# Router products that take the second token tile before its division by std, tokens on partitions, and two more weight units loaded ahead

## The chip, the cores and the metric

One core of a Trainium2 chip runs the whole program. The metric is the device time of one execution in microseconds (us), the median of several runs. The core has a matrix engine (PE; its weight loads are listed as PEld), a vector engine (DVE), a scalar engine (ACT), a general engine (POOL) and a queue that issues DMAs (SP). They run side by side and wait for each other by semaphores. PE reads its operands from SBUF and writes to eight PSUM banks of 128 partitions by 512 floats.

## The reference

The model has two layers over 256 tokens of 1024 features. Layer 0 mixes tokens with multi-head latent attention, layer 1 with an mLSTM. Behind each mixer stands a mixture of experts (MoE). After each of the four sublayers comes `x = LayerNorm(alpha * x + sublayer(x))`. The MoE is, for each token:

```
scores = sigmoid(x @ router_w)                      # 16 experts in 4 groups
sel    = scores + router_b                          # the two best of each group, the best group
gate   = the two scores of the chosen experts, divided by their sum
y     += gate[e] * ((silu(x @ w_gate[e]) * (x @ w_up[e])) @ w_down[e])
```

and the LayerNorm ahead of it is `(x - mean) * rsqrt(var + eps) * g + b`. All is float32. The weights of one MoE layer are 96 MiB and the kernel streams them from HBM once.

## The kernel before

**Tokens and tiles.** The 256 tokens are two tiles (t = 0, 1) of 128 tokens on partitions: `x_tok[:, t, 1024]`. The router and the experts want features on partitions, so PE transposes `x_tok` in pieces of 128 by 128 (`turn_x`, L1541, L1548), four of them in one PSUM bank (one "half"), and ACT (`turned_x`, L657, L662) or DVE (`turned_x`, L955, L958) copies a half to `xT`.

**LayerNorm ahead of the router** (`layer_norm`, L904; n = 0 and n = 2). DVE adds `alpha * x` to the mixer's output in PSUM (L923) and takes statistics (L927, L929) half by half. It then makes the centred half times gain (L934), takes the reciprocal of ACT's square root (`rstd_root`, L651; L940) and makes `x_tok` as that times rstd plus bias (L943). Each of the two L943 raises `ln_done`.

**Router** (`moe` of PE, L1564). PE transposes tile 0, starts the MoE's output sums of tile 0 with `alpha * x_tok` (`start_sum`, L1577, L1579, two products of 512 columns each as fp32 takes two passes), multiplies the router's weights (stationary, 16 columns) with `xT` of tile 0 (`logits`, L1569, L1573; eight products of 128 columns, again in two passes), and does the same for tile 1 once all of it has been copied (`x_turned`, L1553). The logits have experts on partitions. ACT takes their sigmoid (L750). PE turns that so that tokens are on partitions (L1592), DVE copies it and adds the router's bias (L1087, L1088). DVE then ranks the experts (`ranks`, L1092, from L1098 on), makes the mask (L1123), and PE counts the places of the tokens in each expert with products of the mask (L1600 to L1604). Between the turned scores and the mask PE starts one more sum and makes 14 products that nobody reads (`unread`, L1559, L1562). DVE makes slot numbers from the places (L1148, L1153) and one-hot tiles from them (L1134). With these PE gathers the tokens of four experts (L1612) from two parts of `x_tok`: `x_hi`, rounded by ACT (`leading_part`, L739, L741), and `x_lo`, the rest, by POOL (L599).

**Experts.** Eight pairs of experts follow, in a loop of four pairs on each engine (PE: L1695). Each pair uses 12 weight units of 1 MiB: eight for gate and up (L1655), four for down (L1686). The gated outputs are added to the sums by one-hot products (L1628). The units lie in a ring of 16 slots: 12 in `ring`, four at the end of `arena`.

**SP's order.** SP issues every load in program order, each behind its own wait. For a layer's MoE (`moe`, L441) it loads the first 16 units as their places come free, then the gain and bias of the next LayerNorm into `ln_gb` (`next_ln`, L436), reads how many extra rounds the routing needs (none with these inputs), and then refills: unit n is loaded when PE has used unit n - 16 (L451 to L463). Behind layer 0 come the units of the mLSTM (L494 to L499), the first ten gated by the MoE's last units.

**Behind the experts of layer 0.** ACT waits for the sums (L782), copies the leading part of the mLSTM's first weights (`first_part(0)`, L784, L678), takes the statistics of tile 1 (L788 to L802) while DVE works on tile 0, and copies the turned tile 0. POOL makes the low parts of the first three half units (L628), DVE waits for the third before it clears the pads (L1234, L1235), and ACT's first copy of the mLSTM (L822) waits for the pads.

## Time and profile before

| | us |
|---|---|
| median of 3 runs | 778.68 (778.26 to 779.73) |
| the profiled execution | 780.3 |
| its span, first to last instruction | 778.6 |
| PE busy | 737.8 (95%) |
| DVE busy | 321.7 (41%) |
| ACT busy | 201.3 (26%) |
| POOL busy | 59.7 (8%) |
| mean granted PE clock, as a share of full speed | 0.99 |

The durations below come from the one profiled execution. A line of the timeline tells when an instruction or a run of alike instructions started, how long it took, its engine and line in the kernel, and what it wrote and read. PE's records overlap, as its products are pipelined; the distance between starts is what one costs. The chain of waits is followed back from the last instruction to what released each step, so its pieces don't overlap.

### The profile page before, as it was taken

To read this page: it belongs to the slowest core of one execution; us is meant where nothing else is said; L and a number is where in the kernel's file an instruction comes from. 1 tells how busy PE (TensorE), PEld (TensorE's weight loads), DVE (VectorE), ACT (ScalarE), POOL (GpSimd) and SP (SyncE) were. 2 spreads that over 40 slices of the span, in tenths; PEclk is the share of its full clock that TensorE was granted. 3 is DMA by queue.
4 is the path that set the end of the run, shared out by engine and by line. 5 is a ranking of instruction groups with operands and counts; after the bars stand their busy time and mean duration, and the time that the engine had idled before them with its cause. 6 is when DMAs were issued, how large, how long until landed. Compare 5 with 4: busy or idle time off the path is not lost.

```text
span 778.6 us, 10432 instructions
## 1 busy us (share of the span) xinstructions
PE 737.8 (95%) x3912; PEld 437.2 (56%) x3912; DVE 321.7 (41%) x665; ACT 201.3 (26%) x359; POOL 59.7 (8%) x111
## 2 busy tenths in 40 slices
PE   7889989999999999999999999979999999999984
PEld 6757454444334443389998997757544344434431
DVE  5635262221122111278884778866421122112215
ACT  4324021010011000176554655342210011001103
POOL 2040020000000000042320000001100000000000
PEclk9999999999999999999999999999999999999998
DMA  8947556999999999994333432059699999999992
GB/s 330 415 176 320 216 216 252 423 420 420 421 422 421 423 420 422 423 420 186 109 109 109 163 109 109 0 222 385 263 423 420 420 421 421 421 422 421 422 422 95
DMA packets 35592, 245.87 MB, mean 316 GB/s; under 512 B 4320, under 2 KB 5088, under 8 KB 7008
## 3 DMA queue, kind: packets, MB, share of 16 engines
q1 hardware_dynamic: 35552, 245.36, 77.4%
q8 instruction: 23, 0.38, 0.2%
q14 instruction: 17, 0.14, 0.0%
HBM read 244.29 MB, written 1.05 MB: 315 GB/s over the span
## 4 chain that ended last, share of the span: by engine, by line
PE 71%; DVE 8%; SPq 8%; DMA 7%; ACT 3%; issue 2%; DVEq 0%; ACTq 0%
PE bank L1655 20%; PE bank L1686 11%; SPq L457 7%; DMA ring<-in_moe 7%; PE bank L1612 4%; PE bank L1485 4%; PE bank L1628 3%; PE bank L1714 3%; PE bank L1715 3%; PE bank L1716 3%; PE bank L1473 2%; PE bank L1853 2%; PE bank L1854 2%; PE bank L1855 2%; DVE w_lo L1232 1%
## 5 line engine op out<-in xcount | busy, mean ns | idle before, releaser
L1194 DVE TENSOR_TENSOR arena<-arena,bank 128x512 f32<-128x512 f32 x16 | 11.0, 687 | 220.1 <-ACT arena L766 220.1
L1655 PE MATMUL bank<-ring,x_tok 128*64 128x512 f32 x384 | 85.9, 596 | 3.8 <-DMA ring<-in_moe 3.8
L1686 PE MATMUL bank<-ring,arena 128*64 128x512 f32 x384 | 85.0, 595 | 0.0
L1655 PE MATMUL bank<-ring,xT 128*64 128x512 f32 x384 | 84.0, 593 | 0.6 <-issue 0.6
L1716 PE MATMUL bank<-xT_r,w_lo 128*128 128x256 f32 x248 | 70.5, 284 | 0.0
L766 ACT ACTIVATE arena<-bank 128x512 f32<-128x512 f32 x16 | 9.6, 597 | 228.1 <-PE bank L1655 228.1
L1655 PEld LDWEIGHTS bank<-ring,x_tok 128*64 128x64 f32 x384 | 26.5, 137 | 59.2 <-issue 50.0
L1655 PEld LDWEIGHTS bank<-ring,xT 128*64 128x64 f32 x384 | 27.5, 137 | 54.0 <-issue 53.7
L1686 PEld LDWEIGHTS bank<-ring,arena 128*64 128x64 f32 x384 | 26.5, 137 | 49.6 <-issue 48.0
L1714 PE MATMUL bank<-xT_r,w_hi 128*128 128x256 f32 x168 | 49.9, 297 | 0.0
L1715 PE MATMUL bank<-w_hi 128*128 128x256 f32 x168 | 48.2, 287 | 0.0
L1716 PEld LDWEIGHTS bank<-xT_r,w_lo 128*128 128x128 f32 x248 | 47.9, 193 | 0.0
L1232 DVE TENSOR_TENSOR w_lo<-ring,w_hi 128x1024 fp32r<-128x1024 f32 x30 | 40.1, 1347 | 15.4 <-ACT w_hi L678 15.3
L1205 DVE TENSOR_SCALAR ye_hi<-bank,arena 128x512 fp32r<-128x512 f32 x16 | 12.0, 751 | 68.7 <-PE bank L1686 68.7
L774 ACT ACTIVATE arena<-bank,arena 128x512 f32<-128x512 f32 x16 | 11.0, 687 | 103.1 <-PE bank L1686 103.1
L1612 PE MATMUL bank<-one_hot,x_hi 128*128 128x256 f32 x160 | 34.9, 300 | 2.8 <-DVE one_hot L1134 2.8
L678 ACT CAST w_hi<-ring 128x1024 fp32r<-128x1024 f32 x32 | 33.1, 1046 | 5.0 <-PE bank L1855 4.1
L1714 PEld LDWEIGHTS bank<-xT_r,w_hi 128*128 128x128 f32 x168 | 33.0, 196 | 0.5 <-issue 0.5
L1715 PEld LDWEIGHTS bank<-w_hi 128*128 128x128 f32 x168 | 33.0, 196 | 0.2 <-issue 0.2
L605 POOL TENSOR_TENSOR arena<-one_hot,arena 128x256 f32<-128x256 f32 x16 | 9.8, 617 | 301.4 <-PE bank L1664 285.4
L1628 PE MATMUL bank<-ye_hi,one_of_slot 128*128 128x512 f32 x68 | 30.6, 449 | 1.7 <-DVE ye_lo L1214 1.7
L1612 PE MATMUL bank<-one_hot,x_lo 128*128 128x256 f32 x160 | 32.0, 282 | 0.0
(317 smaller groups left out, 1271.2 us busy)
## 6 DMA issues: line engine op xcount, KB each, us to landing
ring<-in_moe SPq DMA_DIRECT2D x144, 1024.0 KB, 17.2
arena<-in_moe SPq DMA_DIRECT2D x48, 1024.0 KB, 20.6
ring<-in_mlstm SPq DMA_DIRECT2D x24, 1024.0 KB, 4.9
ring<-in_mla_o SPq DMA_DIRECT2D x1, 4096.0 KB, 26.6
ln_gb<-in_ln SPq DMA_DIRECT2D x4, 1024.0 KB, 13.4
ring<-in_mla_ukv SPq DMA_DIRECT2D x1, 2048.0 KB, 15.8
ring<-in_mla_in SPq DMA_DIRECT2D x3, 576.0 KB, 8.0
ring<-in_mla_uq SPq DMA_DIRECT2D x1, 1536.0 KB, 11.4
```

What stands on the lines that cost most here:

```text
L457: sp.dma_start(slot(n % MOE_RING), a["moe"][layer, bass.ds(pair, 1), n % PAIR_UNITS] .rearrange("a p n -> (a p) n")).then_inc(sem(LANDED[l ...
L678: nc.scalar.copy(hi, landed).then_inc(sem("w_hi"), 1)
L1232: V.tensor_tensor(lo, landed, hi.bitcast(F32), ALU.subtract).then_inc(sem("w_lo"), 1)
L1473: last = mm(out_bank[:, b * S:(b + 1) * S], w[:, k, col:col + P], rhs[:, k], start=(k == 0), stop=(k == RC - 1))
L1485: last = mm(bank[LN.mla[t][half]][:, :], A.oT[:, h, t * P:(t + 1) * P], wo[:, half, h], start=(h == 0), stop=(h == HEADS - 1))
L1612: last = mm(bank[b][:, j * S:(j + 1) * S], (E.x_hi, E.x_lo)[part][:, t, ds], E.oh[:, t].rearrange("p e s -> p (e s)"), start=(i == 0), sto ...
L1628: last = mm(bank[LN.moe[t][half]][:, :], E.one_of_slot[:, t], part[:, half], start=False, stop=False, skip_group_check=True)
L1655: last = mm(bank[4 + m][side[e], :], xg[:, k, side[e]], w[:, m, e], start=(k == 0), stop=(k == DC - 1), skip_group_check=True)
L1686: last = mm(bank[5 - half][side[e], :], E.hT[:, f, side[e]], w[:, ff, e], start=(f == 0), stop=(f == FC - 1), skip_group_check=True)
L1714: mm(out_bank[:, 0:S], hi[:, k], xT_hi[:, k], start=(k == 0), stop=False, skip_group_check=True)
L1715: mm(out_bank[:, 0:S], hi[:, k], xT_lo[:, k], start=False, stop=False, skip_group_check=True)
L1716: last = mm(out_bank[:, 0:S], lo[:, k], xT_hi[:, k], start=False, stop=(k == DC - 1), skip_group_check=True)
```

## The change

It has four parts.

1. The router's products have `xT` as the stationary and `router_w` as the moving operand, so the logits come out with tokens on partitions, in one bank per tile. The sigmoid writes to `E.sc` directly; the turning of the scores and the copy fall away.
2. Of tile 1 PE transposes the centred tile times gain (`LN_NORM[n]`, written by L934), not `x_tok`. DVE multiplies the product with rstd and adds the logits of the bias `b @ router_w`, for both layers made once: POOL multiplies and adds them up over eight chunks, PE sums over partitions with a product of ones.
3. The two parts of `x_tok` of tile 1 are made by halves, `x_lo` of it on DVE instead of POOL. All four sums start behind the router's products, and the 14 unread products fall away.
4. Units 16 and 17 of each MoE layer are loaded to two more places (`once`): the one a free part of `arena`, the other `ln_gb`, whose next content then is loaded behind the last refill. The ring's slots shift by two, and PE's first turn of four pairs stands ahead of the loop. ACT's `first_part(0)` goes from ahead of the last LayerNorm of layer 0 to behind it.

```
 PE, router
-                turn_x(2 * layer, 0)
-                start_sum(0, 0)
-                start_sum(0, 1)
-                logits(0)
-                turn_x(2 * layer, 1)
-                logits(1).then_inc(sem("logits"), 1)
-                start_sum(1, 0)
-                pe.wait_ge(sem("scores_T"), layer + 1)
                 for t in range(TC):
-                    last = nc.tensor.transpose(bank[SCORES_BANK][:, t * EXPERTS:(t + 1) * EXPERTS],
-                                               E.scT[0:EXPERTS, t * P:(t + 1) * P], ident[0:EXPERTS, 0:EXPERTS])
-                last.then_inc(sem("scores"), 1)
-                start_sum(1, 1)
-                pe.wait_ge(sem("x_hi"), layer * TC + 1)
-                unread(14, bank[5])
+                n = 2 * layer
+                turn_x(n, 0)
+                pe.wait_ge(sem("xT_by_act"), XT_BY_ACT[n] + 1)
+                logits(0, 0)
+                pe.wait_ge(sem("router_by_dve"), ROUTER_STEPS * layer + 1)
+                turn_half(n, 1, 0, LN_NORM[n])
+                pe.wait_ge(sem("xT_by_act"), XT_BY_ACT[n] + 2)
+                logits(0, 1).then_inc(sem("scores"), 1)
+                pe.wait_ge(sem("router_by_dve"), ROUTER_STEPS * layer + 2)
+                turn_half(n, 1, 1, LN_NORM[n])
+                pe.wait_ge(sem("xT_by_act"), XT_BY_ACT[n] + 3)
+                logits(1, 0)
+                pe.wait_ge(sem("xT_by_dve"), XT_BY_DVE[n] + 1)
+                logits(1, 1).then_inc(sem("scores"), 1)
+                pe.wait_ge(sem("ln_done"), n * LN_STEPS + 2 * TC)
+                for t in range(TC):
+                    for half in range(2):
+                        if t and not half:
+                            pe.wait_ge(sem("scores_by_act"), (layer + 1) * TC)
+                        start_sum(t, half)
...
+                def logits(t, half):
+                    for k in range(4 * half, 4 * half + 4):
+                        last = mm(bank[SCORES_BANK[layer][t]][:, 0:EXPERTS], xT[:, k, t * P:(t + 1) * P],
+                                  router_w[:, k, :], start=(k == 0), stop=(k == DC - 1), skip_group_check=True)
 PE, behind the first part of the attention's output
+                    if t == half == 0:
+                        pe.wait_ge(sem("consts"), 1 + 2)
+                        mm(bank[B_LOGITS_BANK][:, 0:2 * EXPERTS], ones[:, :],
+                           b_sum[:, :, :].rearrange("p a e -> p (a e)"), start=True, stop=True
+                           ).then_inc(sem("scores"), 1)
 DVE
+                for half in range(2):
+                    hs = slice(half * 512, half * 512 + 512)
+                    dve.wait_ge(sem("x_hi"), layer * X_PARTS + 1 + half + 1)
+                    V.tensor_tensor(E.x_lo[:, 1, hs], x_tok[:, 1, hs], E.x_hi[:, 1, hs].bitcast(F32), ALU.subtract
+                                    ).then_inc(sem("x_lo"), 1)
+                dve.wait_ge(sem("scores"), layer * TC + 1 + TC)
+                V.scalar_tensor_tensor(out=E.sc[:, 1], in0=bank[SCORES_BANK[layer][1]][:, 0:EXPERTS],
+                                       scalar=rstd[:, 1:2], in1=b_logits[:, layer], op0=ALU.mult, op1=ALU.add
+                                       ).then_inc(sem("router_by_dve"), 1)
+                dve.wait_ge(sem("scores_by_act"), (layer + 1) * TC)
+                own.did(V.tensor_tensor(E.sel, E.sc, router_b[:, :].unsqueeze(1).broadcast_to([P, TC, EXPERTS]),
 ACT
+                act.wait_ge(sem("ln_done"), 2 * layer * LN_STEPS + 2)
+                nc.scalar.copy(E.x_hi[:, 0], x_tok[:, 0]).then_inc(sem("x_hi"), 1)
+                turned_x(2 * layer, 0)
+                rstd_root(2 * layer, 1)
+                turned_x(2 * layer, 1)
+                for half in range(2):
+                    hs = slice(half * 512, half * 512 + 512)
+                    act.wait_ge(sem("ln_done"), 2 * layer * LN_STEPS + 2 + half + 1)
+                    nc.scalar.copy(E.x_hi[:, 1, hs], x_tok[:, 1, hs]).then_inc(sem("x_hi"), 1)
+                act.wait_ge(sem("scores"), layer * TC + 1 + 1)
+                nc.scalar.activation(E.sc[:, 0], bank[SCORES_BANK[layer][0]][:, 0:EXPERTS], ACT.Sigmoid
+                                     ).then_inc(sem("scores_by_act"), 1)
+                act.wait_ge(sem("router_by_dve"), ROUTER_STEPS * (layer + 1))
+                nc.scalar.activation(E.sc[:, 1], E.sc[:, 1], ACT.Sigmoid).then_inc(sem("scores_by_act"), 1)
...
                 act.wait_ge(sem(s + "added"), TC)
-                if layer == 0:
-                    first_part(0)
...
             moe(0)
+            first_part(0)
             first_part(1)
 SP
-                next_ln(2 * layer + 1)
+                sp.wait_ge(sem("ln_done"), LN_STEPS * (2 * layer + 1))
+                sp.wait_ge(sem("xT_made"), LN_STEPS * (2 * layer + 1))
+                for i in range(ONCE):
+                    n = MOE_RING + i
+                    load(once(i), a["moe"][layer, n // PAIR_UNITS, n % PAIR_UNITS], "once_landed")
                 sp.wait_ge(sem(f"moe{layer}_rounds"), 1)
                 extra = extra_pairs(sp, layer)
+                first_refill = MOE_RING + ONCE
+                for at in range(MOE_RING):
+                    n = first_refill + at
+                    sp.wait_ge(sem(f"moe{layer}_used"), at + 1)
+                    load(slot(at), a["moe"][layer, n // PAIR_UNITS, n % PAIR_UNITS], LANDED[layer].format(at))
...
-                refill(extra + (PAIRS - PAIRS_PER_TURN), turn_units - MOE_RING)
+                refill(extra + (PAIRS - PAIRS_PER_TURN), turn_units - first_refill - MOE_RING)
+                next_ln(2 * layer + 1)
 PE, experts
-                with pe.Fori(0, extra + PAIRS, PAIRS_PER_TURN) as first:
+                for c in range(PAIRS_PER_TURN):
+                    expert_pair(0, c, True)
+                with pe.Fori(PAIRS_PER_TURN, extra + PAIRS, PAIRS_PER_TURN) as first:
                     for c in range(PAIRS_PER_TURN):
-                        expert_pair(first, c)
+                        expert_pair(first, c, False)
```

## Rows read from the trace of the kernel before

**Rows 1.** The page, part 2: what DMA moved, in 40 slices.

```profile
GB/s 330 415 176 320 216 216 252 423 420 420 421 422 421 423 420 422 423 420 186 109 109 109 163 109 109 0 222 385 263 423 420 420 421 421 421 422 421 422 422 95
```

**Rows 2.** Chain of waits, layer 0's router: start us, us, engine, tile, line.

```profile
101.01 0.70 DVE arena L923
...
107.83 1.91 PE bank L1573 x16
109.74 1.05 PE bank L1579 x2
...
112.07 3.20 PE bank L1562 x14
...
115.43 0.20 DVE arena L1148
```

**Rows 3.** Timeline, layer 0's router: start us, us, engine, line, operation, tiles, forms.

```profile
102.71 1.41 DVE L934 SCALAR_TENSOR_TENSOR arena<-arena,mean_var,ln_gb 128x512 f32<-128x512 f32 x2
...
104.23 1.42 DVE L943 SCALAR_TENSOR_TENSOR x_tok<-arena,rstd,ln_gb 128x512 f32<-128x512 f32 x2
...
106.99 0.69 DVE L958 COPY xT<-bank 128x512 f32<-128x512 f32 x1 [1.25 <-PE bank L1548]
...
108.10 1.28 ACT L750 ACT_TABLE_LOAD   x1
...
111.38 0.29 DVE L1098 TENSOR_TENSOR arena<-arena 128x128 f32<-128x128 f32 x1
...
114.12 0.19 DVE L1123 SCALAR_TENSOR_TENSOR arena<-arena 128x32 bf16<-128x32 f32 x1
```

**Rows 4.** Timeline, layer 1's router.

```profile
541.70 1.41 DVE L943 SCALAR_TENSOR_TENSOR x_tok<-arena,rstd,ln_gb 128x512 f32<-128x512 f32 x2
...
544.05 0.69 DVE L958 COPY xT<-bank 128x512 f32<-128x512 f32 x1 [0.84 <-PE bank L1548]
...
552.52 0.19 DVE L1148 SCALAR_TENSOR_TENSOR arena<-bank,arena 128x32 f32<-128x32 f32 x1 [0.71 <-PE bank L1604]
```

**Rows 5.** Chain of waits, mLSTM: six one-column fp32 products, 128 columns loaded for each.

```profile
455.09 0.56 PE bank L1823 x6
```

**Rows 6.** Timeline of PE, and its first pair in the chain: expert pairs.

```profile
120.84 13.88 PE bank L1655 x64
...
301.38 7.09 PE L1655 MATMUL bank<-ring,x_tok 128*64 128x512 f32 x32
...
316.11 1.94 PE L1655 MATMUL bank<-ring,x_tok 128*64 128x512 f32 x8 [0.45 <-DMA ring<-in_moe]
...
321.66 7.09 PE L1686 MATMUL bank<-arena 128*64 128x512 f32 x32
...
738.42 7.09 PE L1655 MATMUL bank<-ring,x_tok 128*64 128x512 f32 x32
...
753.30 1.94 PE L1655 MATMUL bank<-ring,x_tok 128*64 128x512 f32 x8 [0.46 <-DMA ring<-in_moe]
```

**Rows 7.** Timeline of ACT, DVE and POOL, end of layer 0.

```profile
331.96 1.05 ACT L678 CAST w_hi<-ring 128x1024 fp32r<-128x1024 f32 x1 [0.97 <-PE bank L1628]
...
334.59 2.12 DVE L943 SCALAR_TENSOR_TENSOR x_tok<-arena,rstd,ln_gb 128x512 f32<-128x512 f32 x2
...
339.08 2.82 POOL L628 TENSOR_TENSOR w_lo<-ring,w_hi 128x1024 fp32r<-128x1024 f32 x1 [3.57 <-ACT w_hi L678]
342.00 2.40 POOL L628 TENSOR_TENSOR w_lo<-ring,w_hi_tail 128x1024 fp32r<-128x1024 f32 x1
...
344.47 0.07 DVE L1235 MEMSET arena<- 128x12 f32 x1 [2.44 <-POOL w_lo L628]
...
345.11 0.38 ACT L822 COPY arena<-bank 128x256 f32<-128x256 f32 x1 [3.19 <-PE bank L1731]
```

**Rows 8.** Busy time by stretch: window, us; PE, PEld, DVE, ACT, POOL; PEclk, DMA share, GB/s.

```profile
104.00:108.00 4.00, 3.11 (x26) 2.51 (x27) 2.40 (x11) 1.44 (x2) 0.00 (x0) 1.00 1.01 424
...
442.50:444.80 2.30, 2.30 (x14) 2.03 (x13) 0.86 (x1) 2.19 (x3) 0.00 (x0) 1.00 0.45 100
444.80:448.40 3.60, 3.60 (x19) 3.60 (x19) 3.56 (x12) 2.71 (x6) 0.00 (x0) 0.53 0.55 230
```

More of the change, by code:

```diff
@@ L89 @@
 COL_INVF = COL_SKIP + IC
-COLS = COL_INVF + 1
+COL_LNB = COL_INVF + 1
+COLS = COL_LNB + 2 * DC
 class Steps:
@@ L397, in m_weights, with once @@
             return ring[:, at:at + D], hi, w_lo[:, at:at + D]
+        def once(n):
+            return arena[:, E.once_at:E.once_at + UNIT] if n == 0 else ln_gb[:, :, :].rearrange("p a d -> p (a d)")
         def slot(u):
@@ L592, in _ @@
                                     ).then_inc(sem("gate_w_made"), 1)
+            pool.wait_ge(sem("tables_in"), 32)
+            for layer in range(2):
+                b = cols[:, COL_LNB + layer * DC:COL_LNB + (layer + 1) * DC]
+                own.did(nc.gpsimd.tensor_tensor(b_parts[:, :, :], router_w[:, :, :],
+                                                b.unsqueeze(2).broadcast_to([P, DC, EXPERTS]), ALU.mult))
+                own.settle()
+                for n in (4, 2):
+                    add(b_parts[:, 0:n], b_parts[:, 0:n], b_parts[:, n:2 * n])
+                    own.settle()
+                nc.gpsimd.tensor_tensor(b_sum[:, layer], b_parts[:, 0], b_parts[:, 1], ALU.add
+                                        ).then_inc(sem("consts"), 1)
+                pool.wait_ge(sem("consts"), 1 + layer + 1)
             def moe(layer):
                 s = f"moe{layer}_"
-                for t in range(TC):
-                    pool.wait_ge(sem("x_hi"), layer * TC + t + 1)
-                    nc.gpsimd.tensor_tensor(E.x_lo[:, t], x_tok[:, t], E.x_hi[:, t].bitcast(F32), ALU.subtract
-                                            ).then_inc(sem("x_lo"), 1)
+                pool.wait_ge(sem("x_hi"), layer * X_PARTS + 1)
+                nc.gpsimd.tensor_tensor(E.x_lo[:, 0], x_tok[:, 0], E.x_hi[:, 0].bitcast(F32), ALU.subtract
+                                        ).then_inc(sem("x_lo"), 1)
                 def gates_of(g, side):
@@ L933, in layer_norm @@
                 for half, hs in enumerate(halves):
-                    own.did(V.scalar_tensor_tensor(out=r[:, hs], in0=src[half], scalar=mean_var[:, t, 0:1],
-                                                   in1=ln_gb[:, 0, hs], op0=ALU.subtract, op1=ALU.mult))
+                    last = V.scalar_tensor_tensor(out=r[:, hs], in0=src[half], scalar=mean_var[:, t, 0:1],
+                                                  in1=ln_gb[:, 0, hs], op0=ALU.subtract, op1=ALU.mult)
+                    if n % 2 == 0 and t:
+                        last.then_inc(sem("router_by_dve"), 1)
+                    else:
+                        own.did(last)
+                if n % 2 == 0 and t:
+                    dve.wait_ge(sem("router_by_dve"), ROUTER_STEPS * (n // 2) + 2)
                 finish(n, t, x, r, halves)
@@ L1539, in _, with turn_half @@
                     last.then_inc(sem("y_ready"), 1)
+                    if t == half == 0:
[3 more added lines that the diff above has]
+                           ).then_inc(sem("scores"), 1)
+            def turn_half(n, t, half, src):
+                for k in range(4):
+                    d = half * 512 + k * P
+                    last = nc.tensor.transpose(bank[TURN_BANKS[n][t] + half][:, k * P:k * P + P], src[:, t, d:d + P],
+                                               ident[:, :])
+                last.then_inc(sem("xT_made"), 1)
             def turn_x(n, t):
@@ L1544, in turn_x @@
                     pe.wait_ge(sem("xT_by_act"), XT_BY_ACT[n] + 2)
[L1545 to L1557 removed]
+                for half in range(2):
+                    pe.wait_ge(sem("ln_done"), n * LN_STEPS + 2 * t + half + 1)
+                    turn_half(n, t, half, x_tok)
             def unread(count, out_bank):
@@ L1567, in moe @@
                     pe.wait_ge(sem("small_in"), 16 * 6)
-                def logits(t):
-                    x_turned(2 * layer, t)
-                    for k in range(DC):
-                        last = mm(bank[LOGITS_BANK[layer]][0:EXPERTS, t * P:(t + 1) * P], router_w[:, k, :],
-                                  xT[:, k, t * P:(t + 1) * P], start=(k == 0), stop=(k == DC - 1))
+                def logits(t, half):
+                    for k in range(4 * half, 4 * half + 4):
+                        last = mm(bank[SCORES_BANK[layer][t]][:, 0:EXPERTS], xT[:, k, t * P:(t + 1) * P],
+                                  router_w[:, k, :], start=(k == 0), stop=(k == DC - 1), skip_group_check=True)
                     return last
@@ L1614, in gather @@
                     last.then_inc(sem(s + "gathered"), 1)
-                pe.wait_ge(sem("x_lo"), (layer + 1) * TC)
+                pe.wait_ge(sem("x_lo"), (layer + 1) * X_PARTS)
                 pe.wait_ge(sem(s + "oh"), 2)
@@ L1934 @@
         columns(get("mlstm_conv_b")[0]), columns(get("mlstm_g_out")[0]), columns(get("mlstm_skip")[0]),
-        np.tile(inv_freq, P // HALF)[:, None]], 1)
+        np.tile(inv_freq, P // HALF)[:, None],
+        *[columns(get("ln_b").reshape(4, D)[2 * layer]) for layer in range(2)]], 1)
     arrays["ln"] = np.stack([get("ln_g"), get("ln_b")], 2).reshape(4, 2, D)
```

63 lines of the change are left out of this document (27 added, 36 removed).

## The prediction

> **What bounds the kernel now.** I read the page first (one core, 778.6 us span, a program of 95% PE), then the chain of waits for the two stretches where an MoE layer's router runs and for the end of its expert pairs, then the timeline of PE, ACT, DVE and POOL in those stretches. The whole has three kinds of time. (1) The expert pairs: 64 up products of a pair take 13.88 us, back to back [rows 6]. DMA runs at 421 GB/s from about 136 us to 350 us [rows 1], so a unit of 1.049 MB takes 2.49 us; a pair of 12 units needs 29.9 us, while PE takes 25.7 for a pair: 120.84 to 328.75, less 2.79 of waits (below), is 205.1 for eight, the last four slot products not counted [rows 6]. The 16 units loaded ahead cover that until the eighth pair, where PE waits for weights four times. (2) The router, from the last y product (101.0) to the first one-hot tile: DVE, ACT and PE take turns in one chain. (3) The mLSTM, PE-bound but for its first microseconds.
>
> **Router, layer 0.** Before: after y at 101.01 DVE makes variance, centred and scaled tile (L934, 102.71, 0.71 per half), applies std and bias (L943, 104.23), PE transposes half 1 only at 105.86, the DVE copy of the last half ends 107.69, and all 16 router products of tile 1 stand behind it, to 109.74 [rows 2, 3]. Then come the sigmoid, two transposes, a copy and the bias: the ranks start at 111.38, the mask is ready at 114.31. But PE reaches the place products only at 115.3, since the second pair of sums and 14 unread products (3.20 us) stand ahead of them [rows 2]: DVE goes on at 115.43.
>
> After, in the same coordinates:
> - y products are followed by one new 32-column product pair, 0.1 us each by the 0.093 of a 128-column load with one column (0.56 for six, [rows 5]): +0.2 on the path of layer 0 alone, rounded to 0.25 with its issue. POOL makes its operand in some ten small steps after 51 us, under 5 us in all, and y's first part ends near 80: hidden.
> - Tile 0's router products don't wait for rstd's ACT step any more: the ACT copies follow the transposes, about 101.6 to 102.7.
> - A half of router products is 8 instructions with 128-column fp32 loads and 16 columns. No row has this form; bounds 0.093 [rows 5] and 0.12 (1.91/16, L1573, [rows 2]); I take 0.1, 0.8 per half, with 0.7 to 1.0 as ends.
> - Centred halves are there at 103.41 and 104.12, not 104.94 and 105.65 [rows 3]. PE: transposes to 104.1, products (0,1) to 104.9, transposes to 105.45, products (1,0) to 106.25. DVE's own last copy is late next: it stands behind L943 and memsets, so it goes at 105.77 to 106.47 instead of 106.99. Products (1,1) end at 107.4.
> - DVE now takes the second tile's x_lo from POOL: 2 x 0.7 = 1.4 us, to 107.87. So DVE, not PE, is what the score waits for: 0.18 for scale and bias, then ACT's sigmoid of 0.3. The table load (1.28) [rows 3] moves to about 106.35 and ends at 107.65, hidden with 0.5 to spare. Ranks start at 108.7, 2.7 earlier; with the same 2.93 of DVE steps the mask is ready at 111.65.
> - PE: four sums of 1.05 [rows 2] from 107.4 end at 111.6, almost exactly then. The unread products are gone. Five place products and the hand-over took 115.30 to 115.43 and would have followed the mask by about 0.45; DVE goes on at 112.1, against 115.43: 3.3, less the 0.25 = **3.1 us**. The ends: 2.5, if a half of products takes 1.0 and PE's sums so end at 112.2, and 3.3 with the new product pair hidden.
>
> **Router, layer 1.** The same steps; DVE's L943 ends 543.11 and its last copy, at 544.05, can go at 543.25 [rows 4]: 0.8 earlier instead of 1.2. x_lo ends 545.35, ranks 546.25, mask 549.2, sums 549.1, next DVE step 549.6 against 552.52 [rows 4]: **2.9 us**, ends 2.3 and 3.2.
>
> **Two more units.** Last pair of layer 0: 301.38 to 318.05 is 16.67 for products that take 13.88: 2.79 lost. Layer 1: 738.42 to 755.24, 2.94 lost [rows 6]. The units 16 and 17 go in the stretch before the first pair, where DMA is idle (GB/s 252 in the slice of 117 to 136, [rows 1]); all transfers after that land 2 x 2.49 = 4.98 earlier relative to PE. That exceeds both waits, so they go wholly: **2.8 + 2.9 = 5.7 us**, not 10. What is late next: unit 95, landing near 326.0 before, is 321.0 after, needed at about 324.2. From unit 34 on the gate is two units later in the transfers' order than before (unit n still waits for n-16). The tightest is unit 36, the 19th transfer after the first at 122.97: it may go when the first down unit of the second pair is used, about 165.9, and DMA comes to it at 167.8. DMA doesn't run dry. LayerNorm's gain and bias (1 MB) moves behind the last refill and lands near 323.5. L934 needs it: that runs for 1.5 us ahead of L943's 334.59 [rows 7], so from 333.1, less the 2.8 won: 330.3. The first mLSTM unit lands at 326 and is needed after 334. Both are hidden.
>
> The peeled PE turn replaces one backward branch by a loop entry; before, the branch cost 0.33 of PE idle. I count 0, bounds -0.3 and +0.3.
>
> **End of layer 0.** first_part(0) moves from ahead of ACT's LayerNorm sums (331.96, 1.05) to behind them and two copies. ACT's rstd and so DVE's L915 come 0.7 earlier, also because DVE's L943 (2.12 for two halves that take 1.42 elsewhere) no longer runs beside POOL [rows 7, 3]. But POOL makes the first three low parts in a row, and now all three come after this point. First_part(0) runs at 337.4, POOL waits until DVE's L943 ends at 338.98, then 2.3 + 2.4 + 2.4: the third ends at 346.1, not 344.4 [rows 7]. DVE's pads (344.47) wait for the third, and ACT's first mLSTM copy (345.11) waits for the pads: it goes at 346.3. The chain of waits goes through ACT and DVE from there to 355.96, PE has only 0.54 idle in it. So **1.2 us lost**; bounds: 0.75 gained, if PE alone decided, and 1.6 lost.
>
> The Trainium skill, GPSIMD Engine Reference, Specifications, has POOL share its SBUF interfaces with VectorE when DVE has two SBUF inputs; The 2.12 beside POOL against 1.42 alone agrees. By that rule the loss is the 1.2 above; without it, it would be 0.9.
>
> **Sum.** 3.1 + 2.9 + 5.7 - 1.2 = 10.5. The profiled execution took 780.3 (span 778.6 and 1.7 around it): 769.8. The median of the runs is 1.6 lower: 778.7 - 10.5 = **768.2 us**.
>
> **Rivals.**
> A. PE's clock falls in the router. The stretch from 101.2 to 107.4 keeps only transposes and 16-column products, and 14 dense unread products go. For: at 442.5 PE ran 2.3 us of 4-row products and was then granted 0.53 for 3.6 us, 1.2 GHz instead of 2.4 [rows 8], 1.8 us lost. Against: the router before, with PE busy for 3.11 of 4 us and with short gaps, kept 1.00 [rows 8]. The sums then end 1.8 late, or the gathers do; nothing has slack. 1.8 in each layer: 771.8; in one, 770.0.
> The Trainium skill, TensorE: Matmul & The Clock Gate, Part 1, says that the throttled state is the default and activity releases it: by it this rival is the natural danger of taking the unread products out. The 442.5 row shows that PE busy by the record isn't enough.
> B. The late low parts cost nothing, since ACT has other slack: 768.2 - 1.9 = 766.3.
> C. The prefetch doesn't do what it says: its units still queue with the first refills (layer 1 has five units and these two from 538 on, done at 556.8 by 2.49 each, first refill 557.2). Then 5.7 shrinks; none of it: 773.9.
> D. Slower: the gain-and-bias load. It is one broadcast behind 16 queued units, and DVE can't start L934 without it. It is computed to land 6.8 us before its use in either layer. Each us beyond that is lost fully, twice. To eat 10.5 it must land 12 us later than computed; say 13: 780.6. For it: it is issued last of all and has no other way in. Against: at 421 GB/s its bytes take 2.5 us, as any unit's.
>
> **Chances.** Forecast 0.58; A 0.17; B 0.10; C 0.09 (part or whole); D 0.04; rest 0.02. All but D and a part of the rest are faster by over 0.2% (1.6 us, about what a measurement of this kernel can tell): faster 0.94, same 0.02, slower 0.04. The range takes in B, both falls of A, and the sizes of the router's unknowns: 765.5 to 773.
>
> **What would show it.** L1148's counterpart on DVE at 112.3 instead of 115.43 in layer 0, and at 552.52 - (3.1 + 2.8 - 1.2 + 2.9) = 544.9 in layer 1. No wait for ring<-in_moe in the eighth pair. The sums ending within 0.3 of the mask. ACT's first mLSTM copy waiting for DVE's pads. Granted clock 1.00 from 101 to 125. The forecast is wrong if PE's clock halves, if L1655 still waits for DMA, or if L934 of the MoE LayerNorm waits for ln_gb.

## The result and the profile after

| | before | changed |
|---|---|---|
| median of 12 runs, us | 778.47 (776.78 to 782.23) | 775.34 (770.99 to 777.24) |
| the profiled execution, us | 780.3 | 776.62 |
| its span | 778.6 | 774.9 |
| PE busy | 737.8 | 738.4 |
| mean granted PE clock | 0.990 | 0.976 |

The ratio is 0.9946, 95% interval 0.9932 to 0.9961: the change makes the kernel 0.5% faster, 3.1 us by the medians, where 10.5 were forecast. The time lies above the range given, 765.5 to 773.

The chain of waits cuts both spans at the same events, so the difference can be laid out. Each stretch runs from the instruction named to the next one named.

| stretch, from | before | after | difference | forecast |
|---|---|---|---|---|
| start, to DVE's first step behind y | 101.01 | 102.88 | +1.87 | +0.25 |
| router of layer 0, to the first expert product | 19.83 | 18.53 | -1.30 | -3.3 |
| eight pairs, to ACT behind the last down products | 207.95 | 204.87 | -3.08 | -2.8 |
| end of layer 0, to PE's L1769 (L1831 after) | 27.17 | 28.37 | +1.20 | +1.2 |
| mLSTM, to DVE's first step behind it | 176.26 | 177.73 | +1.47 | 0 |
| router of layer 1, to the first expert product | 25.71 | 25.10 | -0.61 | -2.9 |
| eight pairs | 208.07 | 204.85 | -3.22 | -2.9 |
| tail | 12.6 | 12.57 | 0 | 0 |
| sum | 778.6 | 774.9 | -3.7 | -10.5 |

The pairs gave a little more than forecast, the move in the end of layer 0 cost what was forecast, and the two routers gave 4.3 us less. The page of the changed kernel, parts 1 and 2, beside [rows 1]:

```profile
PE 738.4 (95%) x3882; PEld 441.0 (57%) x3882; DVE 324.2 (42%) x670; ACT 202.3 (26%) x363; POOL 57.6 (7%) x117
...
PEclk9999989999999999999999999999899999999998
...
GB/s 319 418 207 303 217 260 233 423 421 420 421 422 419 422 421 421 421 421 186 118 109 75 168 122 126 0 155 395 336 419 420 422 420 419 422 421 420 422 420 115
```

PE is busier by 0.6 us although 28 unread products and the turned scores are gone, so some of its products took longer. The chain of waits of the changed kernel (start us, us, engine, tile, line) answers to [rows 2]:

```profile
102.88 0.70 DVE arena L957
...
105.38 0.66 PE bank L1600 x4
106.03 0.80 PE bank L1625 x8
106.83 0.74 PE bank L1600 x4
107.57 3.23 PE bank L1625 x16
110.80 5.06 PE bank L1631 x8
...
116.00 0.20 DVE arena L1198
...
117.36 4.06 PE bank L1668 x32
```

The first eight instructions with 16 columns take 0.80, 0.1 each, as forecast. The next sixteen take 3.23, twice that each, and eight instructions of the sums (two to a sum) 5.06 instead of the 4.2 that four sums of 1.05 would take. The chain runs through PE here, not through DVE's ranks. Why they are longer stands in the busy time by stretch (window, us; PE, PEld, DVE, ACT, POOL; PEclk, DMA share, GB/s), against the 1.00 of [rows 8]:

```profile
105.00:107.00 2.00, 1.64 (x16) 1.62 (x16) 1.93 (x5) 0.59 (x1) 0.00 (x0) 0.98 1.05 442
107.00:110.00 3.00, 3.00 (x17) 3.00 (x15) 2.53 (x10) 2.71 (x4) 0.00 (x0) 0.50 0.99 418
110.00:113.00 3.00, 3.00 (x7) 1.79 (x8) 1.64 (x7) 0.22 (x1) 0.00 (x0) 0.50 1.02 431
113.00:115.00 2.00, 2.00 (x5) 0.88 (x4) 1.73 (x10) 0.00 (x0) 0.00 (x0) 0.81 1.04 438
...
546.00:549.00 3.00, 3.00 (x5) 1.37 (x5) 2.30 (x11) 0.22 (x1) 0.00 (x0) 0.50 0.99 412
```

From 107 to 113 the granted clock is 0.50, 1.2 GHz instead of 2.4, while PE's busy time is the whole of each window. The same happens in layer 1. The timeline of the changed kernel shows that everything beside PE was ready, against [rows 3] and, for the last three lines, [rows 7]:

```profile
110.91 0.23 DVE L1134 SCALAR_TENSOR_TENSOR arena<-bank,rstd,b_parts 128x16 f32<-128x16 f32 x1 [1.37 <-PE bank L1625]
...
114.39 0.19 DVE L1173 SCALAR_TENSOR_TENSOR arena<-arena 128x32 bf16<-128x32 f32 x1
...
332.07 1.42 DVE L983 SCALAR_TENSOR_TENSOR x_tok<-arena,rstd,ln_gb 128x512 f32<-128x512 f32 x2
...
343.40 0.07 DVE L1285 MEMSET arena<- 128x12 f32 x1 [4.68 <-POOL w_lo L661]
343.57 0.37 ACT L856 COPY arena<-bank 128x256 f32<-128x256 f32 x1 [4.93 <-DVE arena L1285]
```

DVE waited 1.37 us for the slow products of the last half, and the mask (114.58) was ready 1.3 us ahead of the end of the sums (115.85). Counted from DVE's first step behind y, its step behind the place products (L1148 before, L1198 now) was forecast at 11.1 and came at 13.1.

### The profile page after: what moved, and what is told of

Read it like the earlier page. It is cut to its first block, busy times and chain, and to the rows that moved or that the text cites. A ratio compares the mean times of both kernels' runs of the same rounds, so it can differ in the third digit from the quotient of the medians.

```text
span 774.9 us, 10255 instructions
## 1 busy us (share of the span) xinstructions
PE 738.4 (95%) x3882; PEld 441.0 (57%) x3882; DVE 324.2 (42%) x670; ACT 202.3 (26%) x363; POOL 57.6 (7%) x117
## 3 DMA queue, kind: packets, MB, share of 16 engines
HBM read 244.30 MB, written 1.05 MB: 317 GB/s over the span
## 4 chain that ended last, share of the span: by engine, by line
PE 86%; DVE 7%; ACT 3%; issue 1%; POOL 1%; DMA 1%; SPq 0%; DVEq 0%; ACTq 0%
PE bank L1715 29%; PE bank L1746 14%; PE bank L1668 5%; PE bank L1684 5%; PE bank L1535 4%; PE bank L1776 3%; PE bank L1778 3%; PE bank L1777 3%; PE bank L1523 2%; PE bank L1915 2%; PE bank L1916 2%; PE bank L1917 2%; PE bank L1483 1%; PE bank L1631 1%; DVE w_lo L1282 1%
## 5 line engine op out<-in xcount | busy, mean ns | idle before, releaser
L1715 PE MATMUL bank<-ring,x_tok 128*64 128x512 f32 x448 | 97.9, 594 | 0.0
L1715 PE MATMUL bank<-ring,xT 128*64 128x512 f32 x320 | 70.6, 593 | 0.0
L1715 PEld LDWEIGHTS bank<-ring,x_tok 128*64 128x64 f32 x448 | 31.5, 137 | 62.3 <-issue 59.4
L1715 PEld LDWEIGHTS bank<-ring,xT 128*64 128x64 f32 x320 | 22.9, 137 | 44.2 <-issue 43.5
L1715 PE MATMUL bank<-arena,xT 128*64 128x512 f32 x176 | 39.0, 594 | 0.1
## 6 DMA issues: line engine op xcount, KB each, us to landing
ln_gb<-in_ln SPq DMA_DIRECT2D x4, 1024.0 KB, 28.8
```

What stands on the lines that cost most here:

```text
L1715: last = mm(bank[4 + m][side[e], :], xg[:, k, side[e]], w[:, m, e], start=(k == 0), stop=(k == DC - 1), skip_group_check=True)
```

## The experiments

The theory after the result was: the router's loss is PE's clock (rival A), because the router now keeps PE on 16-column products and transposes. Its rivals: the four sums are simply too much work ahead of the place products, whatever the clock; the moved first_part or the prefetch disturbs the router; the unread products were all that had held the clock. Each ratio below is to the kernel before as it was timed alongside, with its 95% interval.

### The parts of the change by themselves

**The prefetch alone**: the kernel before with the two once places, SP's new order, the peeled turn and the late gain-and-bias load.

```
...
+                    load(once(i), a["moe"][layer, n // PAIR_UNITS, n % PAIR_UNITS], "once_landed")
...
+                refill(extra + (PAIRS - PAIRS_PER_TURN), turn_units - first_refill - MOE_RING)
+                next_ln(2 * layer + 1)
...
```

> The kernel before with the two extra units, the peeled turn and the late gain-and-bias load alone; router and first_part(0) as before. Theory 1 (the prefetch paid in full in the changed kernel: 3.08 and 3.22 us between the first up product and the end of the eighth pair; what was missed lies in the router's clock): 5.7 to 6.3 us faster than before, some 772.5, no wait for ring<-in_moe in the eighth pair, PE clock 1.00 in both routers. Theory 2 (the expert pairs shrank for another reason, or the late gain-and-bias load costs elsewhere): under 3 us faster.

Measured: 772.8 us against 779.25, 0.9913 (0.9891 to 0.9934), 6.5 us. The router takes 19.85 and 25.71 us, as before, and the two stretches of eight pairs take 204.95 and 204.97, 6.1 us less together. (Its mLSTM, which the edit doesn't touch, was 2.6 us shorter than in the profiled execution before, and its start 1.2 longer, both by falls of the clock that come and go.) The ratio is no higher than the 0.9946 of the whole change, so the rest of the change added nothing to the prefetch. No pair waits for weights. In the table of groups, the idle time ahead of the products that had waited in the kernel before (first line) is gone in the changed kernel:

```profile
L1655 PE MATMUL bank<-ring,x_tok 128*64 128x512 f32 x384 | 85.9, 596 | 3.8 <-DMA ring<-in_moe 3.8
...
L1715 PE MATMUL bank<-ring,x_tok 128*64 128x512 f32 x448 | 97.9, 594 | 0.0
L1746 PE MATMUL bank<-ring,arena 128*64 128x512 f32 x384 | 85.7, 595 | 0.0
```

**Everything but the prefetch**: `ONCE = 2` becomes `ONCE = 0`.

> The changed kernel with no extra unit (the count set to 0): new router and moved first_part(0) alone. Theory 1: the clock falls to half in both routers; the router gives 1.3 and 0.6 us, the end of layer 0 takes 1.2, the clock lottery some more, so within 1.5 us of before, on either side (777 to 780), and four waits for weights are back in the eighth pair. Theory 2 (the router is worth its forecast 6 us and the prefetch little): 4 to 5 us faster.

Measured: 780.2 us against 779.25, 1.001 (0.999 to 1.0029). The router's rewrite and the move together show no gain: the gain of the change is the prefetch's. In the profile the chain has the waits for weights back, and the clock falls to 0.50 again in the routers (0.68 over 107 to 110, 0.75 over 110 to 113). In layer 0 the fall came only behind the products, in the sums, and the router took 17.37 us.

**first_part(0) back in its old place**, the rest as changed.

```
                 act.wait_ge(sem(s + "added"), TC)
+                if layer == 0:
+                    first_part(0)
...
             moe(0)
-            first_part(0)
```

> The changed kernel with first_part(0) back ahead of ACT's LayerNorm sums, one line moved. Theory 1 (three low parts on POOL in a row, 7.50 us in the chain, hold up the pads, and PE idles long enough for its clock to fall near 354): 1.2 us less by the chain and up to 1.5 more where the clock no longer falls: 1.2 to 2.7 faster than the changed kernel, 772.6 to 774.1; POOL's w_lo no longer in the chain, clock 1.00 in 350 to 360. Theory 2 (ACT's LayerNorm sums come 1 us later, which takes all of it back): the same as the changed kernel within 0.5.

Measured: 771.95 us against 779.25, 0.9905 (0.9883 to 0.9928). From DVE's ye_lo to PE's first mLSTM product behind the pads the profile has 25.97 us; the kernel before has 25.98 (329.98 to 355.96). So the move is the cause of the 1.2 us. POOL's `w_lo` is out of the chain, and the clock is 1.00 from 350 to 360. The median is lower than the expected 772.6 to 774.1. The clock in layer 0's router fell all the same (0.50 from 107 to 113), so the move is not what lowers it there.

**The sums of tile 0 earlier**, between the transposes of tile 0 and its products, as before the change.

```
                 turn_x(n, 0)
+                start_sum(0, 0)
+                start_sum(0, 1)
...
                     for half in range(2):
+                        if t == 0:
+                            continue
```

> The changed kernel with the two sums of tile 0 (2.1 us of dense 512-column products) back between tile 0's transposes and its router products; nothing added or left out. Theory 1 (clock): dense work every few us keeps the clock at 1.00 through both routers; 16 products of tile 1 end at about 110.1 instead of 110.8 and place products start at 114.2 instead of 115.85: 1.5 us per router, 3 us in all, 772.3. Theory 2 (the 16-column products are slow by their weight loads and not by the clock): the router products come 1.5 us later and nothing is won: 775 to 777, with the clock 1.00 or not.

Measured: 773.02 us against 779.25, 0.9921 (0.9897 to 0.9946). The interval overlaps that of the changed kernel (0.9932 to 0.9961). Chain of waits of this kernel:

```profile
101.87 1.72 PE bank L1631 x4
...
106.15 2.68 PE bank L1625 x16
...
109.56 3.75 PE bank L1631 x4
```

Four sum instructions, a half of the sums, take 3.75 at 0.50; the same four took 1.72 at full clock, ahead of the products. Only the two sums of tile 1 stand behind the products and they still end last. Dense work ahead of the narrow products did not hold the clock. The routers take 17.85 and 23.73 us, 0.7 and 1.4 less than in the changed kernel, so the place of the sums matters somewhat; the rival "too many sums, whatever the clock" fails, since half as many still end last at 0.50. The time came near the 772.3 of the first theory, but not by its mechanism, a clock of 1.00.

**Both edits**, first_part(0) back and the sums early.

> fp_back and sums_early together, products 16 columns wide as in the changed kernel. The narrow twin of wide_sums_fp. Theory 1: the clock falls in both routers as it did in sums_early, 770 to 771.5, 2 us above wide_sums_fp. Theory 2: the same as wide_sums_fp within 0.5.

Measured: 770.58 us against 780.54, 0.9868 (0.9836 to 0.99). The clock still fell, from 107 to 118 in layer 0, so that the 32 gathers took 5.59 instead of 4.07; the router of layer 0 took 18.86 us and that of layer 1 26.25, more than the 25.71 before the change.

### The width of the products alone

The test of the theory changes nothing but the number of moving columns: the same eight products of a half, with the same stationary and the same results in the first 16 columns, but the router's weights repeated eight times by a stride of zero, 128 columns. PE has more to do, so any theory without the clock expects it to be slower.

```
...
-    last = mm(bank[SCORES_BANK[layer][t]][:, 0:EXPERTS], xT[:, k, t * P:(t + 1) * P],
-              router_w[:, k, :], start=(k == 0), stop=(k == DC - 1), skip_group_check=True)
+    last = mm(bank[SCORES_BANK[layer][t]][:, 0:P], xT[:, k, t * P:(t + 1) * P],
+              router_w[:, k, :].unsqueeze(1).broadcast_to([P, P // EXPERTS, EXPERTS]),
+              start=(k == 0), stop=(k == DC - 1), skip_group_check=True)
```

**Wide, with first_part(0) back**:

> The kernel fp_back with every router product made 128 columns wide: the 16 columns of router_w stand eight times in the moving operand, the scores use the first 16. The same number of products and loads, eight times the columns. Theory 1 (the clock falls since 16-column products keep PE's array almost empty): the clock stays at 1.00 in both routers; products take 0.12 instead of 0.10 each at full clock and instead of 0.20 at half, the four sums 4.2 instead of 5.1 to 6.4 in the chain; from the y products' end to the first expert product some 17.0 us in layer 0 and 23 in layer 1, 1.5 to 2 us per router won: 768 to 769. Theory 2 (the clock falls by the gaps between PE's instructions, not by their width): the clock falls as before and the wider products cost 0.3 to 0.6 us more: 772 to 773.

Measured: 768.94 us against 780.54, 0.9857 (0.9829 to 0.9885); the narrow kernel with the same move undone stood at 0.9905 (0.9883 to 0.9928). Chain of waits of the wide kernel, layer 0 and layer 1:

```profile
102.52 0.70 DVE arena L958
...
108.03 1.17 PE bank L1626 x8
...
113.79 0.77 DVE one_hot L1185 x2
...
114.70 4.07 PE bank L1669 x32
118.77 9.59 PE bank L1716 x43
...
542.74 5.57 PE bank L1669 x32
```

Now the chain of layer 0 goes through DVE's ranks and the mask, not through PE. The router takes 16.25 us (102.52 to 118.77), 2.3 less than in the changed kernel and 3.6 less than before. The sums take 3.60 in the timeline, below; those of the changed kernel took 5.22 in the same view:

```profile
109.03 3.60 PE L1632 MATMUL bank<-x_tok,alpha_ident 128*128 128x512 f32 x8
...
114.70 0.48 PE L1669 MATMUL bank<-one_hot,x_hi 128*128 128x256 f32 x2 [1.39 <-DVE one_hot L1185]
```

But PE now idles ahead of the gathers, 0.40 us for the mask and then 1.39 for the one-hot tile. The pauses are the same in both layers; in layer 1 the clock falls in the gathers, 5.57 for 32 that take 4.07, and in layer 0 it doesn't. What decides between them stays open. The busy time by stretch of the same kernel:

```profile
542.00:543.00 1.00, 0.26 (x2) 0.29 (x3) 0.96 (x7) 0.00 (x0) 0.00 (x0) 1.00 1.01 426
543.00:544.00 1.00, 1.00 (x7) 1.00 (x7) 0.86 (x6) 0.00 (x0) 0.00 (x0) 0.50 0.99 418
```

**Wide, sums early, first_part(0) back**:

> wide_fp with the two sums of tile 0 between tile 0's transposes and its router products. Theory 1: the clock is 1.00 as in wide_fp; the sums delay tile 1's products by 1.5 us, which the two remaining sums behind them give back in part: within 0.7 of wide_fp, 768 to 769.5. If wide_fp's clock falls and this one's doesn't, the width alone wasn't enough. Theory 2 (gaps): the clock falls here too and the time is that of sums_early less the 1 to 2.5 of first_part(0), 771.

Measured: 769.94 us against 780.54, 0.9867 (0.984 to 0.99). The products kept 1.00, but with fewer sums behind them PE idles longer, 1.15 us for the mask and then 1.39 for the one-hot tile, and the clock falls in the gathers of both layers (5.55 and 5.51 us). Its narrow twin is the kernel with both edits above (0.9868). Busy time by stretch in layer 0, the narrow twin first:

```profile
105.00:107.00 2.00, 2.00 (x22) 2.00 (x20) 1.70 (x9) 1.70 (x4) 0.00 (x0) 1.00 1.05 442
107.00:110.00 3.00, 2.26 (x12) 2.00 (x13) 2.31 (x7) 1.61 (x3) 0.00 (x0) 0.65 1.02 431
...
105.00:107.00 2.00, 2.00 (x20) 2.00 (x19) 1.57 (x10) 1.34 (x3) 0.00 (x0) 1.00 1.05 442
107.00:110.00 3.00, 2.26 (x17) 1.92 (x16) 2.56 (x6) 1.97 (x4) 0.00 (x0) 1.00 1.03 434
```

PE is busy for the same 2.00 and 2.26 us in both; only the narrow one loses the clock there. The time of the whole doesn't tell them apart, much as the second theory for the narrow twin had it: the wide one loses in its gathers part of what it saves before (routers 18.22 and 23.95 us against 18.86 and 26.25).

**The wide router without the prefetch** (`ONCE = 0` in the wide kernel):

> wide_fp without the two extra units (count 0): the new router at its full clock and first_part(0) in its old place, so the router alone. Theory 1 (forecast steps of the router were right but for the clock): from the y products' end to the first expert product 16.3 us in layer 0 (19.83 before) and 22.3 to 24 in layer 1 (25.71), 5.5 to 7 us faster than the kernel before. Waits for weights return in the eighth pair. Theory 2 (the router's gain can't be had on top of a DMA-bound ending, since the first refill starts with the first product and the last unit sets the end): under 3 us faster.

Measured: 774.92 us against 779.55, 0.9942 (0.9921 to 0.9962), 4.6 us, where the narrow router without the prefetch (and with the move) gave none. That lies between the two theories. Its chain still has a fall in the gathers of both layers, which puts its routers at 17.73 and 23.98 us, and the waits for weights:

```profile
112.71 5.56 PE bank L1669 x32
...
288.19 25.85 DMA ring<-in_moe
...
547.23 5.56 PE bank L1669 x32
...
720.88 26.57 DMA ring<-in_moe
```

The gains of the two parts add up: 0.9942 times 0.9913 is 0.9856, and the wide kernel, which has both, stands at 0.9857. So the router's gain is not lost on top of the waits for weights.

### What the unread products did

**The kernel before without its 14 unread products** in each layer.

```
-                unread(14, bank[5])
```

> The kernel before without its 14 unread products per router; nothing else. Theory 1 (what PE's clock needs is dense products in the router): the router's 128-column products and early sums keep the clock up to the mask, but with 3.2 us less dense work it may fall for the gathers or the first expert products: at 1.00 it is 0.9 us faster per router (place products at 114.4 instead of 115.3), 777; where it falls, 1.8 us per router slower, 780 to 781. Theory 2 (the unread products did nothing but delay the place products): 1.8 us faster, clock 1.00 in both routers.

Measured: 783.35 us against 780.54, 1.0034 (1.0016 to 1.0052): taking work away from PE makes the kernel slower. Its routers take 21.64 us instead of 19.83 and 26.98 instead of 25.71, together 3.1 more, and the median is 2.8 higher, more than either theory had. Chain of waits, then busy time by stretch:

```profile
116.06 0.77 DVE one_hot L1134 x2
...
116.97 6.54 PE bank L1611 x32
```

```profile
113.00:115.00 2.00, 0.00 (x0) 0.00 (x0) 1.73 (x10) 0.00 (x0) 0.00 (x0) 1.00 0.22 90
115.00:118.00 3.00, 1.30 (x10) 1.26 (x11) 2.72 (x16) 0.00 (x0) 0.00 (x0) 0.63 0.03 5
118.00:121.00 3.00, 3.00 (x16) 3.00 (x16) 1.25 (x6) 0.24 (x1) 1.19 (x2) 0.50 0.00 0
```

Its narrow stretch, 104 to 113, keeps 1.00: here the products are 128 columns wide (16 by 128 results) and the clock falls only behind the pause. So the clock was lost in a router in two separate places: at narrow products, and behind a pause ahead of the gathers. The unread products had covered the second; the change removed them and added the first.

**The wide kernel with five unread products** ahead of the gathers.

```
+                pe.wait_ge(sem("x_hi"), layer * X_PARTS + 1)
+                unread(5, bank[5])
```

> wide_fp with 5 unread dense products (1.15 us) between the place products and the gathers, where PE waits 1.39 us for DVE's one-hot tile. Theory 1 (too little dense work in the 3 us ahead of the gathers): clock 1.00 through layer 1's gathers, which took 5.57 us instead of 4.06; 1.5 us faster where the clock fell, nothing lost where not: 767.5 to 768.9. Theory 2 (the fall in layer 1 comes from the stretch further back): the clock falls again and the time is wide_fp's.

Measured: 766.3 us against 779.55, 0.9828 (0.9803 to 0.9852), the fastest of all. The granted clock is 1.00 in every window of both routers, gathers take 4.07 in both layers, the routers 16.23 and 22.50 us. Its interval overlaps that of the wide kernel without them; the 1.5 us of layer 1's gathers in the profile is what shows the gain. Of the wide routers without the five products, five of six lost the clock in their gathers; with them, here and in the last kernel below, none of four.

**The changed kernel once more**, timed beside the kernel with five unread products:

> The changed kernel once more, beside the two above on one chip. Theory 1: its clock falls to half in both routers again, from before the last router products to the sums' end (some 7 us in layer 0, 5 to 6 in layer 1), and its time is 5.5 to 7 above wide_fill: 774 to 776. The falls elsewhere (24 to 28, 354 to 362) come and go between executions. Theory 2 (the falls in the routers come and go too): at least one router at 1.00 and about 2 us less.

Measured: 773.94 us against 779.55, 0.9928 (0.9906 to 0.995). The routers take 18.52 and 26.43 us, so the loss repeats, with the fall starting a little earlier in layer 0 (0.60 over 105 to 107) and ahead of tile 1's transposes in layer 1. The end of layer 0 takes 28.35, and the clock falls behind it again.

**The changed kernel, wide and filled, first_part(0) where the change has it.** This is the change with the clock held in its routers; besides the width it has the five unread products.

> The changed kernel, first_part(0) moved as in the change, with 128-column router products and the 5 unread products ahead of the gathers: the change with its router at full clock and nothing else different. Theory 1 (the forecast's sum of 10.5 us was right but for the clock in the router, 4 to 5 us): the clock is 1.00 in both routers, and the time is 1.2 us above wide_fill by the chain through POOL and up to 2.5 above it where the clock falls near 354: 767.5 to 769, some 5.5 us below the changed kernel, beside the forecast of 768.2. Theory 2 (with the router faster something else turns up that was covered): over 770.

Measured: 767.77 us against 780.33, 0.9849 (0.9824 to 0.9874). The 768.2 forecast for a full clock is a ratio of 0.9865 and lies inside this interval; the gain by the medians, 12.6 us, is 2 more than the 10.5 forecast, so the nearness of the two times is partly luck. Chain of waits:

```profile
101.80 0.70 DVE arena L957
...
107.31 1.17 PE bank L1625 x8
...
112.58 1.26 PE bank L1615 x5
...
113.97 4.07 PE bank L1670 x32
118.04 4.01 PE bank L1717 x17
```

The router of layer 0 takes 16.24 us, the one of layer 1 22.50; the forecast, put the same way, was 16.5 and 22.8. The end of layer 0 takes 28.34, so the move costs its 1.2 with the clock held too. Counted from DVE's first step behind y, the scores are ready for DVE at 6.8 us (forecast 6.9), the ranks start at 7.5 (7.7), the sums end at 10.1 (10.6), the mask is ready at 10.4 (10.6), and DVE goes on behind the place products at 10.8 (11.1). So the steps that were forecast for layer 0's router hold within half a us where the clock is 1.00. A sum takes 0.90 there, not 1.05 (3.60 for eight instructions).

## Why the prediction was wrong, point by point

**The step that failed** is the router's, in both layers: it sized the sums at 1.05 each and the second tile's products at 0.8 per half, on the statement that the granted clock would be 1.00 from 101 to 125. They took 1.27 and 1.6, mostly at 0.50. That left 1.3 of 3.3 us and 0.6 of 2.9: 4.3 us of the 6.8 that are missing in the profiled execution. (The rest is 1.5 in the mLSTM and 1.6 at the start, less 0.6 that the pairs gave beyond the forecast, all below.) The argument against rival A was that the router before kept 1.00 with PE busy for 3.11 of 4 us [rows 8]. That compared busy times. What differed was what PE was busy with: before, products with 128 moving columns; after, products with 16. The wide kernels have the same instructions, loads and waits there and keep 1.00 from the first product to the end of the sums, so this is shown and not only argued. A row in hand pointed that way: at 442.5 PE had been busy for 2.30 of 2.30 us with products of 4 rows, thin in another direction, and was granted 0.53 behind it [rows 8]. (That fall, too, came in seven of the fourteen profiled executions and not in the others.)

**Rival A was the true case**, and it was priced too low and placed too narrowly. 1.8 per layer became 2.0 and 2.3. The fall had a second place, which no rival named: behind the pads of the mLSTM, which the move makes later. Busy time by stretch of the changed kernel:

```profile
353.00:354.00 1.00, 0.00 (x0) 0.00 (x0) 1.00 (x2) 0.81 (x2) 0.00 (x0) 1.00 0.86 352
354.00:357.50 3.50, 2.85 (x17) 2.78 (x18) 3.29 (x7) 2.36 (x6) 1.43 (x3) 0.80 0.50 208
357.50:360.00 2.50, 2.50 (x14) 2.49 (x14) 1.08 (x2) 0.45 (x3) 0.00 (x0) 0.60 0.02 7
```

The mLSTM took 1.47 us longer than before. Both executions have three other falls in it, near 414, 445 and 513 us, so the fourth is what differs. It appeared again in the second run of the changed kernel and in the one with early sums, and not in the changed kernel without the prefetch nor in the last kernel above, which have the move too (1.00 from 354 to 360). None of the nine profiled executions without the move has it. So it goes with the move and isn't forced by it; what decides between these executions stays open. The other falls of the mLSTM come and go likewise: over all fourteen profiled executions it took from 173.3 to 177.7 us.

The Trainium skill, TensorE: Matmul & The Clock Gate, Part 1, says that the throttled state is the default and activity releases it. The kernel without unread products agrees: less PE work, 2.8 us slower. The busy time in the records did not tell the fall: the narrow twin above was busy for all of 105 to 107, as the wide one was, and only its clock fell behind it.

**The start of the span**, forecast +0.25, measured +1.87. Of this 1.3 is again the clock, 0.62 over 24 to 28 us (L1523's 80 products took 18.80, in other executions 17.50). That fall is no part of the change: it came in four of the fourteen profiled executions (changed, prefetch alone, wide, and the old kernel without unread products) and not in ten, the second one of the changed kernel among the ten. From the start of those 80 products to DVE's first step behind y the kernel before takes 75.55 us (25.46 to 101.01). The changed one takes 75.77 in its second execution (25.66 to 101.43), and 75.79 in its first (25.79 to 102.88, less the 1.30). So the new product pair costs 0.22, where 0.2 and some issue, 0.25 together, were forecast. The last 0.3 lies ahead of those 80 products (25.79 against 25.46), which scatters from execution to execution.

**The prefetch**: forecast 5.7, measured 3.08 + 3.22 = 6.3 in the profile, and 6.5 us when done alone. Its mechanism is as forecast, waits in the eighth pair gone and not ten us won. Rival C is out. The extra is 0.3 in each layer, the upper end of what was allowed for the peeled turn, and it is the branch: ahead of the fifth pair PE idled 0.33 and 0.31 us before (223.82 and 660.91, issue). With the peeled turn it idles 0.06 and 0.05, and 0.06 and 0.04 where the turn is peeled but no unit is added. The forecast counted 0 for it.

**The gain-and-bias load** (rival D): no step of the chain waits for it, and where the chain passes DVE's centring of the MoE's LayerNorm (the kernel with first_part(0) back) it goes 0.02 us behind the statistics; and the median from issue to landing is 28.8 us on the page, which is queueing ahead of time and not a wait. D is out.

**The end of layer 0**: forecast +1.2, measured +1.20, and 25.97 against 25.98 with the move undone, so rival B is out. The steps are those forecast: the third low part comes last, the pads wait for it (4.68) and ACT's first mLSTM copy for the pads (4.93). DVE's pair of L983 takes 1.42 without POOL beside it, where it took 2.12 [rows 7]. The exact hit is partly luck. The forecast had POOL wait until DVE's second L943 had ended; by the profile, POOL started its three low parts 0.5 us before the end of that pair (335.85 against 336.33), and took 7.50 us for them instead of 7.1. Against DVE's ye_lo, ACT's first mLSTM copy came 1.0 later than before, not 1.2, and the other 0.2 came behind it.

**In the router, the steps beside PE** came as forecast: the table load hidden, DVE's own last copy late next. The forecast had DVE's x_lo end 0.5 us behind PE's last products; in the last kernel above, with its wider products, they end 0.03 us apart and DVE's chain starts on time. One step was missed: in layer 1 DVE's second centred half is held 0.72 us (540.28, issue), while POOL still makes tile 0's low part. Before, its pair showed the same 1.8 us, so it is a stall that both kernels have, and it explains no difference.

## What to carry to other kernels

Before taking work off PE or making its products narrower, read what the granted clock did behind the narrow stretches that the kernel already has, and price every product behind the new narrow stretch at 1.2 GHz as well as at 2.4. A product with 16 moving columns took nearly as long here as one with 128: widening it by a stride of zero cost 0.09 us for eight instructions, and the router of layer 0 took 2.3 us less than in the changed kernel. Dummy products that nobody reads are not waste until a kernel without them has been timed.

## What the runs showed of the hardware

- Eight fp32 product instructions with 128-column loads take 0.80 us with 16 moving columns (changed kernel, 106.03) and 0.89 with 128 (wide kernel with early sums, 104.30), at full clock. So the narrow form does an eighth of the columns in nine tenths of the time.
- The same eight took 1.6 to 1.9 us at 0.50. The clock fell in the narrow products or right behind them in both layers of all six profiled executions that have them, also where PE had been busy for all of the 7 us before (early sums, 100 to 107). With wide products it fell between the first product and the end of the sums in none of five.
- 1.7 us of sums put right ahead of the narrow products didn't prevent the fall (early sums, 0.50 over 107 to 110).
- A pause of 1.4 us ahead of the gathers, behind the narrower work of a router, was followed by 0.50 in some routers and not in others (wide kernel: layer 1 yes, layer 0 no). Five unread products in the pause kept 1.00 in all four routers where they stood.
- Falls of the clock come and go between executions of the same program: the two profiled executions of the changed kernel differ by 1.45 us up to y's first DVE step and by 1.3 in layer 1's router. A gain of one or two us can't be read from one profiled execution of each kernel.
